# Differential self-attention in a decoder layer: both row maxima of a step ahead of the combination of the step before

## The diff under test

The order of VectorE's work in a turn.

In turn n VectorE makes maximum 0 and maximum 1 of step n one after the other, and then the combination of step n - 1. The instructions are the same, and so are their waits; only their order on VectorE differs.

```diff
             for n in range(NS + 3):
                 if n < NS:
                     attn_max(n, 0)
+                    attn_max(n, 1)
                 if 1 <= n <= NS:
                     attn_comb(n - 1)
-                if n < NS:
-                    attn_max(n, 1)
                 if n < 3:
                     y_norm(5 + n)
                 if n < 2:
```

## The program it belongs to

```python
def block(i):                                   # a query tile of 128 rows
    ...
    s = jnp.einsum('bhcqd,bhckd->bhcqk', qb, k, preferred_element_type=jnp.float32) * scale
    causal = (start + jnp.arange(Q_BLOCK))[:, None] >= key_pos[None, :]
    s = jnp.where(causal, s, -jnp.inf)
    p = jax.nn.softmax(s, axis=-1)
    attn = p[:, :, 0] - lam * p[:, :, 1]        # c = 0 and c = 1
    return jnp.einsum('bhqk,bhkv->bhqv', attn.astype(v.dtype), v)
```

## Where the time went without the edit

| | |
|---|---|
| median of three runs | 1456.95 us (1456.25 to 1458.66) |
| the profiled execution: time, span | 1459.0 us, 1457.3 us |
| granted TensorE clock, mean | 0.996 |
| TensorE matmul busy | 1425.0 us, 98% |
| VectorE busy | 951.2 us, 65% |
| ScalarE busy | 663.9 us, 46% |
| chain that ended last | PE 87%, DVE 4%, ACT 3%, issue 3% |
| the maxima, first and last start | 332.7 and 435.3 us |

### One profiled run, no edit

The page is one execution under the profiler, slowest core; times in us unless marked ns, Lnnn a source line. Parts: engine busy times, 40 slices in busy tenths (PEclk is TensorE's granted clock), DMA queues, the critical chain, the costliest instruction groups (busy, mean ns, idle before and its releaser), DMA issues.

```text
span 1457.3 us, 19675 instructions
## 1 busy us (share of the span) xinstructions
PE 1425.0 (98%) x7272; PEld 1191.8 (82%) x7280; DVE 951.2 (65%) x1559; ACT 663.9 (46%) x1298; POOL 91.1 (6%) x132
## 2 busy tenths in 40 slices
PE   9999999999989999999999999999999999999998
PEld 8889888885669988888888877888888788888886
DVE  4883565628877634543553788887776685467898
ACT  6324222327776523532532565444555464444443
POOL 1000000000001101010000360000000000000011
PEclk9999999999999999999999999999999999999999
DMA  9212011102003612311231343665443797766463
GB/s 320 60 30 58 30 30 29 54 5 87 1 1 116 224 70 83 116 59 44 72 102 58 123 131 116 217 202 180 146 151 130 245 355 251 266 219 193 154 231 130
DMA packets 94606, 185.52 MB, mean 127 GB/s; under 512 B 10160, under 2 KB 28592, under 8 KB 92464
## 3 DMA queue, kind: packets, MB, share of 16 engines
q1 hardware_dynamic: 87312, 153.30, 31.0%
q10 hardware_dynamic: 7200, 30.97, 6.4%
HBM read 142.30 MB, written 41.94 MB: 126 GB/s over the span
## 4 chain that ended last, share of the span: by engine, by line
PE 87%; DVE 4%; ACT 3%; issue 3%; DMA 1%; SPq 1%; ACTq 0%; DVEq 0%; POOLq 0%; POOL 0%
PE ps L2180 26%; PE ps L2182 26%; PE ps L2181 26%; PE ps L2381 1%; PE ps L2239 1%; PE ps L2420 1%; PE ps L2322 1%; ACT probs L1009 1%; DMA x_in<-in_x_dram 1%; PE ps L2400 1%; DVE nmax L1658 1%; PE ps L2325 1%; ACT junk L849 0%; PE ps L2340 0%; PE ps L2541 0%
## 5 line engine op out<-in xcount | busy, mean ns | idle before, releaser
L2180 PE MATMUL ps<-wh,oph 128*128 128x512 f32 (+1 forms) x576 | 214.9, 373 | 0.0
L2182 PE MATMUL ps<-wh,opl 128*128 128x512 f32 (+1 forms) x576 | 211.0, 366 | 0.0
L2181 PE MATMUL ps<-wl,oph 128*128 128x512 f32 (+1 forms) x576 | 210.3, 365 | 0.0
L2180 PE MATMUL ps<-d_ring 128*128 128x512 f32 x448 | 174.4, 389 | 2.1 <-DVE d_ring L2054 2.1
L2181 PE MATMUL ps<-d_ring 128*128 128x512 f32 x448 | 174.3, 389 | 0.0
L2182 PE MATMUL ps<-d_ring 128*128 128x512 f32 x448 | 174.3, 389 | 0.0
L776 POOL TENSOR_TENSOR rms<-stat,mhalf 128x1 f32<-128x1 f32 (+2 forms) x59 | 54.6, 926 | 1316.4 <-DVE stat L1389 1294.8
L2182 PEld LDWEIGHTS ps<-wh,opl 128*128 128x128 f32 x576 | 108.1, 188 | 18.0
L2180 PEld LDWEIGHTS ps<-wh,oph 128*128 128x128 f32 x576 | 108.2, 188 | 16.6 <-ACT vt L969 0.2
L2181 PEld LDWEIGHTS ps<-wl,oph 128*128 128x128 f32 x576 | 108.4, 188 | 16.5
L1307 ACT ACTIVATE d_ring<-left_raw 128x512 fp32r<-128x512 f32 x112 | 70.5, 629 | 96.7 <-PE ps L2182 77.5
(11 more groups left out here) (362 smaller groups left out, 2930.0 us busy)
## 6 DMA issues: line engine op xcount, KB each, us to landing
right_raw<-in_w_down_dram SPq DMA_DIRECT2D x128, 256.0 KB, 4.0
u_kept_s<-us SPq DMA_DIRECT2D x64, 256.0 KB, 2.3
left_raw<-u_kept_s SPq DMA_DIRECT2D x64, 256.0 KB, 2.8
w_blk<-in_w_up_blocks_dram ACTq DMA_DIRECT2D x14, 1024.0 KB, 5.9
left_raw<-u_kept_a SPq DMA_DIRECT2D x48, 256.0 KB, 3.1
raw<-in_w_in_dram SPq DMA_DIRECT2D x16, 512.0 KB, 3.9
u_kept_a<-u SPq DMA_DIRECT2D x24, 256.0 KB, 2.3
x_in<-in_x_dram SPq DMA_DIRECT2D x8, 512.0 KB, 9.0
```

Of the source, the lines that this page charges most:

```text
L2180: te.matmul(o, lh, rh, start=first, stop=False)
L2181: te.matmul(o, lh, rl, start=False, stop=False)
L2182: return te.matmul(o, ll, rh, start=False, stop=last)
```

## Expected

The prediction took TensorE to bound the attention nearly everywhere; 6.8 us of delayed small-tile transposes less 2 us of credit made 4.8 us slower, all passed on: 1461.5 us, range 1456 to 1465.

## Timing with the edit

New time over old: 1.0023, so close to no change.

The changed kernel takes 1461.08 us (median, 1460.11 to 1463.28) against 1457.57 us before, measured side by side: 3.5 us slower, a ratio of 1.0023 (95% interval 1.0014 to 1.0032).

A forecast was written before the change was run, and what follows sets the result against it.

The forecast's parts named there:

- TensorE bounds the attention: Attention, key blocks 5 and 1: TensorE busy 16.23 of 17.00 us, at most 0.77 us of three pairs to win.
- The slack and the delay: Small tiles' combinations: moved behind the next large tile's second maximum, exceeding 0.55 us of slack; transposes late, 6.8 us in all.
- The large combinations don't suffer: Large tiles' combinations on VectorE: no loss, since VectorE waited for their exponentials anyway.
- The credit: Attention pairs: earlier small-tile exponentials win half of TensorE's idle time of 0.26 us a pair, about 2 us over 16.
- All passed on: End of the attention: the whole 4.8 us reaches the kernel's time, since the following projections wait for the attention.

The follow-up runs named there:

- the short maximum: Kernel before, its order kept, with the second maximum of the large tiles taken over their first 128 keys only: 1457.67 us, ratio 0.9996.
- both halves: The changed kernel: both maxima ahead of the combination in the turns of small and large tiles, against the kernel before: 1461.08 us, ratio 1.0023.

## Afterwards

### Why the prediction was right

The main cause of the 3.5 us: VectorE now makes the second maximum of a large query tile (0.8 to 1.2 us) ahead of the combination of the small tile before it. In the pair of tiles that was read, with 768 and 256 keys, this combination used to end 0.55 us before TensorE needed it; now it comes too late, and TensorE, which bounds this stage and takes its matmuls in order, starts the transposes of fourteen of the fifteen small tiles that have scores ahead of them 0.25 to 0.55 us later after these scores than before. With this done in the turns of the large tiles alone the kernel was 0.44% slower; in the turns of the small tiles alone it took the time of before (ratio 0.9993); and with the changed order but a maximum of 0.28 us in that place the loss was gone (0.9995).

- **TensorE bounds the attention.** Right. With the new order in the turns of the small tiles alone, ScalarE's waits for maxima fell from 20.6 us to 1.1 us, with no measurable difference in time; 10 us less work of VectorE in the order of before made none either (0.9996).
- **The slack and the delay.** The prediction set 0.86 us of a second maximum at 768 keys against 0.55 us of slack and forecast about 0.3 us of lateness there, 0.65, 0.5 and 0.25 us at 1024, 896 and 640. Measured in one pair of each size, as the growth of the gap between the mask matmul of the next scores and the small tile's transposes: 0.37 us at 768 keys (0.50 instead of 0.13), and 0.55, 0.47 and 0.31. The four sizes are closer together than forecast. Summed over the fifteen small tiles the growth is 5.7 us against 6.8 forecast. The forecast counted one tile too many: of the large tiles with 1024 keys only three follow a small one, which by its own delays gives 6.2 us. One tile grew by 0.10 us only; it had waited 1.48 us before. The slack at the other three sizes was read from no row; the estimates for them came within 0.1 us.
- **The large combinations don't suffer.** Right: the transposes of the large tiles begin 0.12 to 0.13 us after the mask in the changed kernel, no later than before, because VectorE had to wait for the large tile's second exponential anyway, and the small tile's second maximum fits into that wait; at 768 keys 0.60 us of it are left.
- **The credit.** The prediction took half of TensorE's idle time as won, 2 us spread over 16 pairs of tiles. From the start of the first transposes to that of the last small tile with scores ahead, the changed kernel takes 97.59 us against 93.61: 4.0 us more, so 5.7 - 4.0 = 1.7 us came back. The sum came near by luck, for its place was wrong. A pair of 768 and 256 keys takes 6.19 instead of 5.76 us, so its wait of 0.37 us more comes through in full. With the small turns alone the same stretch is 1.6 us shorter than before, but its pairs of 768 and of 1024 keys take 5.75 and 7.5 us as before; the gain lies in the first step and in the pairs beside the norm of the memory tokens, which VectorE does amid the attention.
- **All passed on.** The prediction let 4.8 us through and the runs show 3.5, with an interval of 2.0 to 4.7 us (0.14 to 0.32%). The two profiled executions differ by 2.1 us only. For these two the traces show why: at the end of the attention the one of before ran at a lower clock. The granted clock at that place, in the kernel before and, two microseconds later, in the changed one (us; busy TensorE, weight loads, VectorE, ScalarE, GpSimd; clock as a share of 2.4 GHz; DMA share, GB/s):

```profile
438.00:444.00 6.00, 4.49 (x27) 4.33 (x26) 3.62 (x10) 3.24 (x8) 1.01 (x1) 0.75 0.01 1
...
440.00:446.00 6.00, 3.92 (x33) 3.79 (x34) 4.34 (x12) 4.70 (x12) 1.01 (x1) 1.00 0.01 1
```

  and the ten matmuls of the value product that fall into it, before and after:

```profile
438.45 2.34 PE L2420 MATMUL ps<-vt,probs_t 128*128 128x128 f32 x10
...
441.62 1.30 PE L2419 MATMUL ps<-vt,probs_t 128*128 128x128 f32 x10
```

  From the end of that stretch (the start of the last small tile's transposes that have scores ahead of them) to the next projection the kernel before took 443.59 - 432.52 = 11.1 us and the changed one 445.61 - 436.48 = 9.1 us. So 1.9 of the 4.0 us lost are not seen in the difference of these two spans. About 1.6 us of it lie in the part with the low clock (6.75 against 5.12 us up to the projection, from 436.84 and 440.49 us on; with the small turns alone, where the clock did not fall, this part took 5.12 us too); 0.3 us are the order's own, a shorter wait for the last large combination:

```profile
435.41 0.66 PE L2400 MATMUL ps<-ident,probs 128*128 128x128 f32 x4 [1.43 <-DVE probs L1668]
...
439.06 0.66 PE L2399 MATMUL ps<-ident,probs 128*128 128x128 f32 x4 [1.13 <-DVE probs L1668]
```

  How often unprofiled executions of either kernel meet this low clock, and so which part of the 3.5 us it takes away, was not measured.

VectorE and TensorE work off their lists in the order written, which is all that the mechanism needs: in the changed kernel a value product of 1.50 us, whose last input was copied by 407.81 us, stands behind a transpose that waits until 408.46 us, and starts only at 408.74 us. The Trainium skill (Perfetto Trace Analysis, "Tensor Engine Instruction (MATMUL, LD_WEIGHTS)") says that VectorE and ScalarE are strict first-in, first-out, and that TensorE's reordering is limited: it can pull weight loads ahead of matmuls in flight. The trace agrees, since the matmuls of the value product were not drawn ahead.

A maximum over 1024 keys takes 1.226 - 0.280 = 0.95 us more than one over 128. The Trainium skill (VectorE: DVE Perf Modes, "The perf-mode tier table") says that a tensor_reduce has only the 1x mode, by that page one element a cycle. At the 0.96 GHz of that page, 1024 - 128 = 896 more keys would be 0.93 us by estimate; the trace agrees within 2%.

### What to carry to other kernels

Where an engine works in order, the order is a list of priorities: ask of each instruction which engine waits for its result and how much slack it has, and put nothing in front of a result for the bounding engine that is longer than that slack. A large wait of an engine that doesn't bound (here 20.6 us of ScalarE) is no promise: look first at the idle time of the bounding one, which is all that a reordering can win. And a reordering that alternates between two kinds of turn is two changes; done one by one, the half that helps or is neutral can be kept without the one that costs.

### What the runs showed of the hardware

The granted clock of TensorE fell to its lower level (1.2 GHz) for a short time at a few places in each execution, and not at the same ones. At the end of the attention it fell with the order of before, also with the short maximum, and in none of the other four kernels. In the one with the small turns only TensorE's idle time ahead of that place was nearly the same as before: the first two rows are the kernel before, the last two the one with the small turns only.

```profile
434.00:436.00 2.00, 0.59 (x5) 0.60 (x6) 1.47 (x4) 0.84 (x5) 0.00 (x0) 1.00 0.00 0
...
438.00:440.00 2.00, 2.00 (x12) 2.00 (x11) 0.93 (x4) 1.31 (x4) 1.01 (x1) 0.50 0.00 0
...
432.00:434.00 2.00, 0.57 (x5) 0.38 (x5) 1.42 (x5) 1.23 (x7) 0.00 (x0) 1.00 0.00 0
...
436.00:438.00 2.00, 2.00 (x20) 2.00 (x19) 1.44 (x4) 1.48 (x5) 0.97 (x1) 1.00 0.00 0
```

TensorE is busy 0.59 and 0.57 of 2 us, and four microseconds later the clock is 0.50 in the one and 1.00 in the other. Further on, the kernel with the large turns only had two such places more than the kernel before:

```profile
876.00:888.00 12.00, 9.70 (x36) 7.54 (x35) 10.43 (x17) 7.20 (x14) 3.55 (x2) 0.86 0.00 0
1146.00:1158.00 12.00, 9.92 (x38) 7.73 (x37) 7.91 (x13) 5.17 (x10) 0.00 (x0) 0.86 0.59 199
```

From the first projection after the attention to the end that execution took 1463.2 - 446.69 = 1016.5 us, against 1457.3 - 443.59 = 1013.7 us before and 1459.4 - 445.61 = 1013.8 us with both halves, with the same instructions. So changes of a few tenths of a per cent here are read from the stretch that was changed and from many runs, not from the difference of two spans. What decides whether the clock falls was not tried.
